# Chunk 0 read whole behind a quarter of x, K and V multiplied side by side, first pv unit split in halves

## The chip, the cores and the metric

One Trainium2 chip, eight cores, each running the same program on its own block of 128 tokens. The time is the device time of one execution in microseconds, which is that of the slowest core. Lower is better.

## The reference

A decoder block in float32 on 1024 tokens of width 1024, depth 1:

```python
h = rmsnorm(x, g_mix)
pu, pv, q, k, v, gate_a, gate_b = split(h @ w_in)        # 512, 512, 512, 128, 128, 1024, 1024
y_a = spatial_gating(gelu(pu), gelu(pv), g_sgu, w_s, b_s)  # within chunks of 128 positions, w_s lower-triangular
y_b = swa_sink_attention(q, k, v, sinks, rel_bias)         # 8 heads, 2 kv heads, window 128, sink, T5 bias
x = x + (sigmoid(gate_a) * (y_a @ w_pa) + sigmoid(gate_b) * (y_b @ w_pb)) @ w_out
up = causal_depthwise_conv(rmsnorm(x, g_ffn) @ w_up, w_conv, b_conv)   # width 3, 2 * 2816 channels
x = x + (silu(gate) * val) @ w_down
return rmsnorm(x, g_final)
```

## The kernel before

Each core holds 258 tokens of x transposed (`xt`: 128 partitions x 8 tiles `k` of the width x 258): the 128 of its own, 2 for the convolution, 128 of the block before. All weights come as *units* of 128 x 1024 floats (512 KB), two units to a *chunk* (1 MB), read once, in the order in which TensorE wants them, into a ring of eight chunks, `raw`. The units are numbered: `U_K` 0 and `U_V` 1 (chunk 0), four of q (chunks 1 and 2), four of pv (`U_PV` 6 to 9, chunks 3 and 4), pu, gates, mixers, output, then the feed-forward part.

Nothing schedules at run time. Each engine has its own hand-written instruction queue, and semaphores order the engines among each other.

- The sync queue (`sp`, "SPq" in the profile) issues nearly all loads: half of x, the bias table and its bucket rows, K, the other half of x, V, chunks 1 and 2 (L395 to L402). Then it waits for `s_rrow` (L403), stores the small bias rows to DRAM, and issues chunks 3 to 5, `w_s`, chunk 6, the band read back from DRAM, chunk 7. From chunk 8 on, each load waits until the chunk eight earlier is used.
- VectorE (`dve`) reverses the bucket rows (L633), makes `nsink` (L635) and `h`, x times the gain `g_mix`, tile by tile (L639), then adds the squares of all eight tiles in one reduction (`ssq1`, L642). It copies the multiplied bias rows (`rrow`, L644), makes `h_lo` (L648), and after TensorE's sum over the partitions `msr`, the reciprocal root `r1` and with it `k_sb`, `v_t` and `q_sb`.
- ScalarE (`act`) starts three small loads (b_s, g_sgu, parameters), waits for the gMLP rows from TensorE (`s_gmT`) and copies them (L475, L477), squares x in two halves (`square_x`, L469), makes `h_hi` (L483).
- TensorE (`pe`) runs twelve warm-up matmuls on ones (L931), the gMLP rows (L936, L938), nine more on ones (L940), K's eight matmuls (L916, as each tile of `h` is ready), the bias rows (L946), V's eight, the sums of squares (L953, L955), then q: four units of eight matmuls. A float32 matmul is two records in the profile, so K is 16 of them.

The units of pv and of `w_down` are multiplied in split form, each operand as a high and a low part in a faster float format: ScalarE makes `w_hi` (`hi`, L459), VectorE `w_lo` (`lo`, L613), and TensorE adds three products lo x hi, hi x lo, hi x hi (`product`, L898 to L900). One pv unit is four such products (two halves of the width, two token blocks), and TensorE comes to pv after q and three transposes of `v_t` (L964). It waits for `s_lo`, which counts finished units, and `s_hlo`.

The first normalisation is applied late: K, V and q are multiplied from unnormalised `h` and scaled by `r1` when they are read out of PSUM.

## Time and profile before

| | |
|---|---|
| median of two runs | 242.93 us (231.6 and 254.27) |
| the profiled execution | 232.19 us |
| its span, slowest core (7) | 230.5 us |
| spans of the other cores | 227.8 to 230.1 us |
| TensorE busy | 96% of the span |
| VectorE, ScalarE busy | 51%, 36% |
| HBM to and from the core | 62.61 MB, 272 GB/s |

The profile shows one execution. Its span runs from the first to the last instruction of the slowest core; the profiled execution's own time is 1.7 us longer. Times of rows are counted from the span's start on the core named. A releaser in square brackets is what ended the idle time just before the row.

### The profile page before, as it was taken

To read this page: it belongs to the slowest core of one execution; us is meant where nothing else is said; L and a number is where in the kernel's file an instruction comes from. 1 tells how busy PE (TensorE), PEld (TensorE's weight loads), DVE (VectorE), ACT (ScalarE), POOL (GpSimd) and SP (SyncE) were. 2 spreads that over 40 slices of the span, in tenths; PEclk is the share of its full clock that TensorE was granted. 3 is DMA by queue.
4 is the path that set the end of the run, shared out by engine and by line. 5 is a ranking of instruction groups with operands and counts; after the bars stand their busy time and mean duration, and the time that the engine had idled before them with its cause. 6 is when DMAs were issued, how large, how long until landed. Compare 5 with 4: busy or idle time off the path is not lost.

```text
span 230.5 us, 4205 instructions; the slowest of 8 cores (227.8 to 230.5 us)
## 1 busy us (share of the span) xinstructions
PE 222.2 (96%) x1700; PEld 208.4 (90%) x1700; DVE 116.4 (51%) x284; ACT 83.0 (36%) x181; POOL 3.6 (2%) x13
## 2 busy tenths in 40 slices
PE   8979999999999999999999999999999999999990
PEld 8859987999997999999999999999999999999970
DVE  0278860149950012323367646656664456644853
ACT  2250340633341403001105563464354343546532
POOL 1001010100000000000000000000000000000000
PEclk9999999999999999999999999999999999999998
DMA  5997999999999788979999989999999999960002
GB/s 130 267 278 220 319 317 302 353 336 330 340 330 346 264 300 280 313 240 215 296 319 350 337 318 272 301 320 326 310 327 303 319 336 301 331 230 0 1 0 91
DMA packets 9641, 62.61 MB, mean 272 GB/s; under 512 B 1256, under 2 KB 1549, under 8 KB 2454
## 3 DMA queue, kind: packets, MB, share of 16 engines
q1 hardware_dynamic: 9324, 62.07, 83.5%
q8 instruction: 13, 0.21, 0.4%
q10 hardware_dynamic: 298, 0.27, 0.4%
q14 instruction: 6, 0.05, 0.1%
HBM read 61.81 MB, written 0.54 MB: 271 GB/s over the span
## 4 chain that ended last, share of the span: by engine, by line
PE 85%; DMA 8%; DVE 3%; SPq 1%; ACT 1%; issue 0%; DVEq 0%
PE ps L916 63%; PE aux L898 4%; PE aux L900 4%; PE aux L899 4%; DMA xt<-in_x 4%; DMA raw<-in_weights 3%; PE ps L898 2%; DVE ssq L642 2%; PE ps L900 2%; PE ps L899 2%; PE aux L988 1%; PE aux L1007 1%; PE aux L997 1%; PE ps L1021 1%; DVE w_lo L613 1%; DVE h L639 0%
## 5 line engine op out<-in xcount | busy, mean ns | idle before, releaser
L916 PEld LDWEIGHTS ps<-h2r,raw 128*128 128x128 f32 x640 | 72.9, 191 | 0.7
L916 PE MATMUL ps<-h2r,raw 128*128 128x130 f32 x640 | 73.1, 275 | 0.0
L916 PE MATMUL ps<-h,raw 128*128 128x130 f32 (+1 forms) x480 | 59.8, 284 | 1.4 <-DVE h L639 1.4
L916 PEld LDWEIGHTS ps<-h,raw 128*128 128x128 f32 x480 | 56.6, 191 | 3.4 <-DVE h L639 1.8
L613 DVE TENSOR_TENSOR w_lo<-raw,w_hi 128x1024 fp32r<-128x1024 f32 x26 | 31.6, 1224 | 34.4 <-ACT w_hi L459 34.3
L459 ACT ACTIVATE w_hi<-raw 128x1024 fp32r<-128x1024 f32 x26 | 27.0, 1051 | 7.7 <-DMA raw<-in_weights 7.7
L575 ACT ACTIVATE conv<-conv 128x128 f32<-128x128 f32 x22 | 6.8, 310 | 44.7 <-DVE conv L827 44.7
L827 DVE SCALAR_TENSOR_TENSOR conv<-ps,par,conv 128x128 f32<-128x128 f32 x80 | 22.4, 343 | 0.0
L898 PE MATMUL aux<-w_hi,f_lo 128*128 128x512 f32 x44 | 18.1, 412 | 0.0
L899 PE MATMUL aux<-w_lo,f_hi 128*128 128x512 f32 x44 | 17.3, 394 | 0.0
L900 PE MATMUL aux<-w_hi,f_hi 128*128 128x512 f32 x44 | 17.3, 394 | 0.0
L569 ACT ACTIVATE conv<-ps,par 128x128 f32<-128x128 f32 x40 | 15.8, 445 | 1.0 <-PE ps L916 1.0
L916 PE MATMUL ps<-mrg,raw 128*128 128x130 f32 x128 | 14.5, 275 | 0.0
L916 PEld LDWEIGHTS ps<-mrg,raw 128*128 128x128 f32 x128 | 14.4, 190 | 0.0
L711 DVE TENSOR_TENSOR gate<-ps,r 128x260 f32<-128x260 f32 x8 | 3.4, 424 | 17.2 <-PE ps L916 17.2
L552 ACT ACTIVATE sq<-xn 128x260 f32<-128x260 f32 x4 | 1.7, 421 | 25.2 <-DVE xn L780 25.2
L900 PEld LDWEIGHTS aux<-w_hi,f_hi 128*128 128x128 f32 x44 | 8.3, 188 | 2.0
L899 PEld LDWEIGHTS aux<-w_lo,f_hi 128*128 128x128 f32 x44 | 8.3, 188 | 1.6
L898 PEld LDWEIGHTS aux<-w_hi,f_lo 128*128 128x128 f32 x44 | 8.3, 188 | 1.6
L916 PE MATMUL ps<-yt,raw 128*128 128x130 f32 x64 | 7.8, 275 | 0.0
L841 DVE TENSOR_TENSOR conv<-conv 128x128 f32<-128x128 f32 x22 | 6.4, 292 | 2.7 <-ACT conv L575 0.4
L916 PE MATMUL ps<-yb,raw 128*128 128x130 f32 x64 | 7.8, 275 | 0.0
(147 smaller groups left out, 190.1 us busy)
## 6 DMA issues: line engine op xcount, KB each, us to landing
raw<-in_weights SPq DMA_DIRECT2D x55, 1024.0 KB, 9.2
xt<-in_x SPq DMA_DIRECT2D x2, 516.0 KB, 7.6
raw<-in_weights SPq DMA_DIRECT2D x2, 512.0 KB, 9.7
band<-band_rows SPq DMA_DIRECT2D x1, 1024.0 KB
gfin<-in_g_final SPq DMA_DIRECT2D x1, 512.0 KB, 9.5
out_dram<-outbuf SPq DMA_DIRECT2D x1, 352.0 KB, 2.8
wsT<-in_w_s SPq DMA_DIRECT2D x1, 256.0 KB, 13.2
out_dram<-outbuf ACTq DMA_DIRECT2D x1, 160.0 KB, 2.7
```

The costliest lines, as they stand in the source:

```text
L459: act.activation(w_hi[:, i % RING, :], raw_of(SPLIT[i]), ACT.Copy).then_inc(s_hi, 1)
L569: act.activation(conv[:, p % NC_BUF, e, :], up_of(p)[:, e, HALO:TOK], ACT.Identity, scale=par[:, w + 2:w + 3], bias=par[:, w + 3:w + 4]).t ...
L575: act.activation(t, t, ACT.Silu).then_inc(s_si, 1)
L613: dve.tensor_tensor(w_lo[:, i % RING, :], raw_of(SPLIT[i]), w_hi[:, i % RING, :].bitcast(F32), ALU.subtract).then_inc(s_lo, 1)
L642: dve.tensor_reduce(ssq1[:, :], sq[:, :, :].rearrange("p k n -> p n k"), AX_X, ALU.add).then_inc(s_ssq, 1)
L711: dve.tensor_tensor(dst, pair_of(job), over2(r1[:, P:EXT]), ALU.mult).then_inc(done, 1)
L827: op = dve.scalar_tensor_tensor(out=c, in0=up_of(p)[:, e, tap:tap + P], scalar=par[:, w:w + 1], in1=c, op0=ALU.mult, op1=ALU.add)
L841: dve.tensor_tensor(c[:, 0, :], c[:, 0, :], c[:, 1, :], ALU.mult).then_inc(s_f, 1)
L898: pe.matmul(dst, s_lo_ap, m_hi_ap, start=first, stop=False)
L899: pe.matmul(dst, s_hi_ap, m_lo_ap, start=False, stop=False)
L900: return pe.matmul(dst, s_hi_ap, m_hi_ap, start=False, stop=last)
L916: mm = pe.matmul(dst, w_tile(u, at0 + k), acts[:, k, cols], start=k == 0, stop=k == kn - 1)
```

## The change

Five things are edited.

- **Loads.** x comes in three parts, tiles 0 and 1, 2 and 3, 4 to 7 (`XB`); K and V come as one load of the whole chunk 0 (`WB`), issued behind the first part of x. The bias table and bucket rows come behind the second part. ScalarE's queue starts the load of the parameters first in place of last.
- **Squares and h.** The reduction of the squares is done in three parts (`fold_x`, tiles 0 and 1, 2 and 3, 4 to 7) and two additions, between the multiplications by the gain (`gain_x`). ScalarE squares the first part ahead of its wait for the gMLP rows, the other two behind it.
- **K and V.** `keys_values` multiplies the tiles of both units in pairs: K's tiles 0 and 1, V's tiles 0 and 1, and so on, into their two PSUM banks. The gMLP rows stand behind the first such pair, the bias rows behind the second.
- **Warm-up.** Eleven matmuls on ones at the start in place of twelve, and none after the gMLP rows in place of nine.
- **First pv unit.** `w_hi` and `w_lo` of the first split unit are made in two column halves with semaphores of their own, and TensorE waits for each half.

```diff
--- before.py
+++ after.py
@@ -47,8 +47,9 @@
 EXT = P + TOK
 OWN = EXT - P
 PREV = OWN - P
-XPARTS = 2
-XK = KD // XPARTS
+XB = (0, 2, 4, 8)
+WB = (0, 8)
+SUMB = (0, 2, 4, 8)
 RC = 3 * P - 1
 NROW = RC + 1
 RB = 3
@@ -97,8 +98,7 @@
 SPLIT = [U_PV + i for i in range(KA)] + [DOWN[i] for i in range(NF)]
 SPLIT_AT = {u: i for i, u in enumerate(SPLIT)}
 SPLIT_LAG = 2
-WARMUP = 12
-WARMUP2 = 9
+WARMUP = 11
 RING = 5
 SLOTS = 4
 NC_BUF = 3
@@ -241,11 +241,13 @@
         s_raw = [sem(f"raw_loaded{i}") for i in range(RAW)]
         s_hi = sem("unit_hi_made")
         s_lo = sem("unit_lo_made")
+        s_hi_half = sem("first_unit_half_hi_made")
+        s_lo_half = sem("first_unit_half_lo_made")
         s_unit = sem("unit_multiplied")
         s_par = sem("params_loaded")
-        s_x = [sem(f"x_loaded{i}") for i in range(XPARTS)]
+        s_x = [sem(f"x_loaded{i}") for i in range(len(XB) - 1)]
         s_rb = sem("bias_table_loaded")
-        s_kv = [sem("k_weights_loaded"), sem("v_weights_loaded")]
+        s_kv = [sem(f"kv_weights_loaded{i}") for i in range(len(WB) - 1)]
         s_gmlp = sem("gmlp_rows_loaded")
         s_ws = sem("w_s_loaded")
         s_gmT = sem("gmlp_rows_spread")
@@ -264,6 +266,7 @@
         s_hlo = sem("h_lo_made")
         s_sq = sem("x_squared")
         s_ssq = sem("x_squares_added")
+        s_part = sem("x_squares_folded")
         s_sum = sem("x_squares_summed")
         s_ms = sem("mean_square_ready")
         s_rc = sem("rsqrt1_ready")
@@ -392,12 +395,19 @@
                 sp.dma_start(raw[:, c % RAW, :, :], weights[c]).then_inc(s_raw[c % RAW], 16)
 
 
-            sp.dma_start(xt[:, 0:XK, :], x[:, 0:XK, :]).then_inc(s_x[0], 16)
+            def load_x(i):
+                sp.dma_start(xt[:, XB[i]:XB[i + 1], :], x[:, XB[i]:XB[i + 1], :]).then_inc(s_x[i], 16)
+
+            def load_kv(i):
+                cols = slice(WB[i] * P, WB[i + 1] * P)
+                sp.dma_start(raw[:, 0, :, cols], weights[0, :, :, cols]).then_inc(s_kv[i], 16)
+
+            load_x(0)
+            load_kv(0)
+            load_x(1)
             sp.dma_start(rb[0:NBUCKET, :], rel_bias).then_inc(s_rb, 16)
             sp.dma_start(brow[0:NBUCKET + 1, :], bucket_rows).then_inc(s_rb, 16)
-            sp.dma_start(raw[:, 0, U_K, :], weights[0, :, U_K, :]).then_inc(s_kv[U_K], 16)
-            sp.dma_start(xt[:, XK:KD, :], x[:, XK:KD, :]).then_inc(s_x[1], 16)
-            sp.dma_start(raw[:, 0, U_V, :], weights[0, :, U_V, :]).then_inc(s_kv[U_V], 16)
+            load_x(2)
             load(1)
             load(2)
             sp.wait_ge(s_rrow, 1)
@@ -456,26 +466,31 @@
                     landed(act, SPLIT[i])
                     if i >= RING:
                         act.wait_ge(s_unit, SPLIT[i - RING] + 1)
+                    if i == 0:
+                        act.activation(w_hi[:, 0, 0:AW], raw_of(SPLIT[0])[:, 0:AW], ACT.Copy).then_inc(s_hi_half, 1)
+                        act.activation(w_hi[:, 0, AW:D], raw_of(SPLIT[0])[:, AW:D], ACT.Copy).then_inc(s_hi, 1)
+                        continue
                     act.activation(w_hi[:, i % RING, :], raw_of(SPLIT[i]), ACT.Copy).then_inc(s_hi, 1)
 
 
+            act.dma_start(par[:, :], params).then_inc(s_par, 16)
             act.dma_start(bs_row[0:1, :], b_s.rearrange("(o g) n -> o (g n)", o=1)).then_inc(s_gmlp, 16)
             act.dma_start(gs_row[0:KA, :], g_sgu.rearrange("(g n) -> g n", g=KA)).then_inc(s_gmlp, 16)
-            act.dma_start(par[:, :], params).then_inc(s_par, 16)
 
             def square_x(i):
-                ks = slice(i * XK, (i + 1) * XK)
+                ks = slice(XB[i], XB[i + 1])
                 act.wait_ge(s_x[i], 16)
                 act.activation(sq[:, ks, :], xt[:, ks, :], ACT.Square, scale=RMS).then_inc(s_sq, 1)
 
             act.wait_ge(s_one, 1)
             act.activation(one[:, :], one[:, :], ACT.Sqrt)
+            square_x(0)
             act.wait_ge(s_gmT, 1)
             for b, bank in enumerate((S1, R1)):
                 act.activation(bs_bc[:, 2 * b:2 * b + 2, :],
                                aux[:, bank, 0:2 * TOK].rearrange("p (g n) -> p g n", g=2), ACT.Copy)
             act.activation(gs_col[:, :], aux[:, S1, 2 * TOK:2 * TOK + KA], ACT.Copy).then_inc(s_gmc, 1)
-            for i in range(XPARTS):
+            for i in range(1, len(XB) - 1):
                 square_x(i)
             for half in range(2):
                 ks = slice(half * KD // 2, (half + 1) * KD // 2)
@@ -609,6 +624,14 @@
             def lo(first, end):
 
                 for i in range(first, end):
+                    if i == 0:
+                        dve.wait_ge(s_hi_half, 1)
+                        dve.tensor_tensor(w_lo[:, 0, 0:AW], raw_of(SPLIT[0])[:, 0:AW], w_hi[:, 0, 0:AW].bitcast(F32),
+                                          ALU.subtract).then_inc(s_lo_half, 1)
+                        dve.wait_ge(s_hi, 1)
+                        dve.tensor_tensor(w_lo[:, 0, AW:D], raw_of(SPLIT[0])[:, AW:D], w_hi[:, 0, AW:D].bitcast(F32),
+                                          ALU.subtract).then_inc(s_lo, 1)
+                        continue
                     dve.wait_ge(s_hi, i + 1)
                     dve.tensor_tensor(w_lo[:, i % RING, :], raw_of(SPLIT[i]), w_hi[:, i % RING, :].bitcast(F32),
                                       ALU.subtract).then_inc(s_lo, 1)
@@ -629,17 +652,36 @@
                 dve.wait_ge(done, 1)
 
             dve.memset(one[:, :], 1.0).then_inc(s_one, 1)
+            dve.wait_ge(s_par, 16)
+            dve.tensor_scalar(nsink[:, :], par[:, C_SINK:C_SINK + NS], -1.0, None, ALU.mult)
+
+            def gain_x(first, end):
+
+                for k in range(first, end):
+                    if k in XB:
+                        dve.wait_ge(s_x[XB.index(k)], 16)
+                    dve.tensor_scalar(h[:, k, :], xt[:, k, :], par[:, C_GMIX + k:C_GMIX + k + 1], None,
+                                      ALU.mult).then_inc(s_h, 1)
+
+            def fold_x(n, dst, done):
+
+                ks = slice(SUMB[n], SUMB[n + 1])
+                dve.wait_ge(s_sq, XB.index(SUMB[n + 1]))
+                dve.tensor_reduce(dst, sq[:, ks, :].rearrange("p k n -> p n k"), AX_X, ALU.add).then_inc(done, 1)
+
+            gain_x(0, 2)
             dve.wait_ge(s_rb, 32)
             dve.tensor_copy(brow_r[0:NBUCKET + 1, ::-1], brow[0:NBUCKET + 1, :]).then_inc(s_br, 1)
-            dve.wait_ge(s_par, 16)
-            dve.tensor_scalar(nsink[:, :], par[:, C_SINK:C_SINK + NS], -1.0, None, ALU.mult)
-            for k in range(KD):
-                if k % XK == 0:
-                    dve.wait_ge(s_x[k // XK], 16)
-                dve.tensor_scalar(h[:, k, :], xt[:, k, :], par[:, C_GMIX + k:C_GMIX + k + 1], None,
-                                  ALU.mult).then_inc(s_h, 1)
-            dve.wait_ge(s_sq, XPARTS)
-            dve.tensor_reduce(ssq1[:, :], sq[:, :, :].rearrange("p k n -> p n k"), AX_X, ALU.add).then_inc(s_ssq, 1)
+            fold_x(0, ssq1[:, :], s_part)
+            gain_x(2, 4)
+            fold_x(1, msr[:, :], s_part)
+            dve.wait_ge(s_part, 2)
+            dve.tensor_tensor(ssq1[:, :], ssq1[:, :], msr[:, :], ALU.add).then_inc(s_part, 1)
+            gain_x(4, KD)
+            dve.wait_ge(s_part, 3)
+            fold_x(2, msr[:, :], s_part)
+            dve.wait_ge(s_part, 4)
+            dve.tensor_tensor(ssq1[:, :], ssq1[:, :], msr[:, :], ALU.add).then_inc(s_ssq, 1)
             dve.wait_ge(s_bm, 1)
             dve.tensor_copy(rrow[0:NROW // RB, :], aux[0:NROW // RB, BIAS, 0:RB * NH]).then_inc(s_rrow, 1)
             for half in range(2):
@@ -930,24 +972,34 @@
             for _ in range(WARMUP):
                 pe.matmul(aux[:, VT, 0:P], ones[:, :], ones[:, :], start=True, stop=True)
 
+            def keys_values(first, end):
+
+                if first in WB:
+                    pe.wait_ge(s_kv[WB.index(first)], 16)
+                for u, job in ((U_K, "k"), (U_V, "v")):
+                    for k in range(first, end):
+                        if u == U_K:
+                            pe.wait_ge(s_h, k + 1)
+                        mm = pe.matmul(ps[:, slot(job), 0:EXT], w_tile(u, k), h[:, k, :], start=k == 0, stop=k == KD - 1)
+                    if end == KD:
+                        mm.then_inc(s_unit, 1)
+
+            keys_values(0, 2)
             pe.wait_ge(s_const, 5)
             pe.wait_ge(s_gmlp, 32)
             for b, bank in enumerate((S1, R1)):
                 pe.matmul(aux[:, bank, 0:2 * TOK], ones[0:1, :], bs_row[0:1, 2 * b * TOK:2 * (b + 1) * TOK],
                           start=True, stop=True)
             pe.transpose(aux[:, S1, 2 * TOK:2 * TOK + KA], gs_row[0:KA, :], ident[0:KA, 0:KA]).then_inc(s_gmT, 1)
-            for _ in range(WARMUP2):
-                pe.matmul(aux[:, VT, 0:P], ones[:, :], ones[:, :], start=True, stop=True)
-            pe.wait_ge(s_kv[0], 16)
-            tile(U_K, ps[:, slot("k"), 0:EXT], h, slice(0, EXT), ready=s_h).then_inc(s_unit, 1)
+            keys_values(2, 4)
             pe.wait_ge(s_rb, 32)
             pe.wait_ge(s_br, 1)
             for e in range(RB):
                 mm = pe.matmul(aux[0:NROW // RB, BIAS, e * NH:(e + 1) * NH], brow_r[0:NBUCKET + 1, e:NROW:RB],
                                rb[0:NBUCKET + 1, :], start=True, stop=True)
             mm.then_inc(s_bm, 1)
-            pe.wait_ge(s_kv[1], 16)
-            tile(U_V, ps[:, slot("v"), 0:EXT], h, slice(0, EXT)).then_inc(s_unit, 1)
+            for k in range(4, KD, 2):
+                keys_values(k, k + 2)
             pe.wait_ge(s_gmc, 1)
             pe.wait_ge(s_ssq, 1)
             pe.matmul(aux[:, R1, 0:EXT], ones[:, :], ssq1[:, :], start=True, stop=True)
@@ -968,10 +1020,13 @@
             open_slot("pv0")
             open_slot("pv1")
             for i in range(KA):
-                pe.wait_ge(s_lo, i + 1)
-                if i == 0:
+                if i:
+                    pe.wait_ge(s_lo, i + 1)
+                else:
                     pe.wait_ge(s_hlo, 2)
                 for k2 in range(2):
+                    if i == 0:
+                        pe.wait_ge(*((s_lo, 1) if k2 else (s_lo_half, 1)))
                     k = 2 * i + k2
                     cols_w = slice(k2 * AW, (k2 + 1) * AW)
                     for b in range(2):
```

## Rows read from the trace of the kernel before

**Rows 1.** The page: busy time of TensorE, and GB/s in the 40 slices.

```profile
PE 222.2 (96%) x1700; PEld 208.4 (90%) x1700; DVE 116.4 (51%) x284; ACT 83.0 (36%) x181; POOL 3.6 (2%) x13
...
GB/s 130 267 278 220 319 317 302 353 336 330 340 330 346 264 300 280 313 240 215 296 319 350 337 318 272 301 320 326 310 327 303 319 336 301 331 230 0 1 0 91
```

**Rows 2.** Spans and mean granted TensorE clock of three cores.

```profile
core 1: 230.1 us, clock 0.999
...
core 4: 227.9 us, clock 0.996
...
core 7: 230.5 us, clock 0.996
```

**Rows 3.** Chain of core 7 in order of time: start, us, what.

```profile
12.79 1.15 DVE h L639 x4
13.94 3.86 DVE ssq L642
...
18.29 7.80 DMA raw<-in_weights
...
27.20 1.24 DVE w_lo L613
...
28.68 0.47 PE ps L898
```

**Rows 4.** Core 4, timeline: start, us, engine, what, count, idle before and its releaser.

```profile
9.36 3.76 PE L916 MATMUL ps<-h,raw 128*128 128x258 f32 x16 [0.54 <-DMA raw<-in_weights]
...
10.71 1.15 DVE L639 TENSOR_SCALAR h<-xt,par 128x258 f32<-128x258 f32 x4 [3.09 <-DMA xt<-in_x]
...
18.59 7.39 PE L916 MATMUL ps<-h,raw 128*128 128x130 f32 x64
...
26.16 0.47 PE L898 MATMUL ps<-w_hi,h_lo 128*128 128x512 f32 x1
```

**Rows 5.** Core 1, timeline: sync queue, ScalarE, TensorE.

```profile
16.33 1.38 SPq L392 DMA_DIRECT2D raw<-in_weights  x3
...
24.87 2.00 ACT L459 ACTIVATE w_hi<-raw 128x1024 fp32r<-128x1024 f32 x2 [5.02 <-DMA raw<-in_weights]
...
27.44 0.47 PE L898 MATMUL ps<-w_hi,h_lo 128*128 128x512 f32 x1 [0.93 <-DVE w_lo L613]
```

**Rows 6.** Core 7, timeline: gMLP rows and second warm-up.

```profile
6.47 1.36 PE L936 MATMUL aux<-gv,ones 1*128 1x260 f32 x4
...
7.76 2.28 PE L940 MATMUL aux<-ones 128*128 128x128 f32 x18
```

**Rows 7.** Core 7, the two warm-ups: duration ns min/median/max, first and last start.

```profile
L931 PE MATMUL aux<-ones x24: 420/421/579, 1.0 to 6.1; 128*128 128x128 f32 x24
...
L940 PE MATMUL aux<-ones x18: 274/275/377, 7.8 to 9.8; 128*128 128x128 f32 x18
```

**Rows 8.** Windows at the end, core 6, then 7: busy us, PEclk, DMA.

```profile
222.00:223.00 1.00, 0.38 (x2) 0.00 (x0) 0.48 (x1) 0.59 (x2) 0.00 (x0) 1.00 0.00 0
...
224.00:225.00 1.00, 0.00 (x0) 0.00 (x0) 0.59 (x1) 0.55 (x1) 0.00 (x0) 0.75 0.00 0
...
224.00:225.00 1.00, 0.98 (x5) 0.45 (x3) 0.66 (x2) 0.30 (x2) 0.00 (x0) 1.00 0.00 0
...
228.00:229.00 1.00, 0.00 (x0) 0.00 (x0) 0.00 (x0) 0.00 (x0) 0.00 (x0) 0.90 0.94 361
```

**Rows 9.** Core 7, timeline: ScalarE and VectorE up to v_t.

```profile
7.87 0.67 ACT L475 ACTIVATE bs_bc<-aux 128x260 f32<-128x260 f32 x2 [4.34 <-PE aux L938]
...
8.48 1.07 ACT L469 ACTIVATE sq<-xt 128x1032 f32<-128x1032 f32 x1
...
17.82 2.33 DVE L648 TENSOR_TENSOR h_lo<-h,h_hi 128x1024 fp32r<-128x1024 f32 x2
...
25.29 0.42 DVE L659 TENSOR_TENSOR v_t<-ps,r 128x258 f32<-128x258 f32 x1
```

## The prediction

> **What bounds the kernel now.** I read the page first. TensorE is busy 96% of the span [rows 1], so only the order of its work and the few gaps in it can matter, and the gaps lie at the start. The spans of the cores differ [rows 2], and the chain of core 7, the slowest, says where [rows 3]: it waits for x until 12.79, then goes through the multiplication by the gain, the reduction of the squares (3.86 us) and, by way of the small `rrow` copy for which the sync queue waits, to the load of chunk 3, issued at 18.29 and landed 7.80 later. Splitting its first unit follows, and the first pv matmul starts at 28.68. Behind it TensorE leads. So I take the start of pv as the hinge. From it to the end core 7 needs 230.5 - 28.68 = 201.8, core 4 227.9 - 26.16 = 201.7, core 1 230.1 - 27.44 = 202.7 [rows 2 to 5]. A microsecond at pv's start is a microsecond at the end, and the metric takes the slowest core.
>
> What sets pv's start differs by core. On core 4, TensorE waits for K's weights until 9.36 and then runs through K, bias rows, V and the sums: q starts 9.23 later, pv 7.57 after that [rows 4]. On core 1 TensorE comes to pv 0.93 too early: chunk 3, issued at 16.33, is split from 24.87 [rows 5].
>
> **The change, part by part.** The rest of the kernel is untouched, so three times move: T0, at which chunk 0 has landed and K and V can start; the arrival of TensorE at pv; the arrival of pv's first operand.
>
> T0. Ahead of K's last byte stood 516 KB of x, 50 KB of small tables and 512 KB of K, with 102 KB of parameters beside them: 1.18 MB, there at 9.36, which is 138 KB per us from the first issue at 0.8. Ahead of x's last byte stood 1.70 MB, there at 10.71 [rows 4]. The change puts a quarter of x and the whole chunk ahead, with the parameters 1.38 MB. Between the two points that gives 9.36 + 1.35 x 0.20/0.52 = 9.9; the tables and the half rows of K no longer break into it, and I take 9.6. Bounds: 10.8 if all of it goes at 138, and 8.4 if half of it goes at the 267 of the page's second slice [rows 1]. The last half of x is behind 0.5 MB more: at 0.27 MB per us 1.8 later, some 12.5, on core 7 14.6.
>
> TensorE's queue from T0. K and V take as many matmuls as before, only interleaved: nothing. Bias rows and sums are the same. The second warm-up (9 calls) is gone; it stood in a wait and gives nothing back. But the gMLP rows, done before K arrived, now stand behind the first quarter of K and V, so behind T0. That block goes from 6.47 to 7.76 on core 7 [rows 6]: +1.2 (0.5 to 2.2). So q starts at 9.6 + 9.2 + 1.2 = 20.0 and TensorE is at pv at 20.0 + 7.6 = 27.6, at full clock.
>
> The clock. The first warm-up's 128-column matmuls take 421 ns, the second's 274 at the same shape [rows 7], at little more than half the spacing (18 in 2.28) [rows 6]. The first ran at 1.2 GHz, the second at 2.4, and the engine had been idle before the first. It had to work from 1.0 until after 6.1 on core 7 to rise. At the other end the granted clock falls again: on core 6 the last matmul ends at 222.4 and the clock falls within 224 to 225; on core 7 the last ends at 225.0 and the clock is full until late in 228 to 229 [rows 8]. So a rest of 2 to 4 us is followed by 1.2 GHz. With eleven warm-ups, which end near 5.9 (22 records at 0.22 from 1.05), and nothing to do until T0, the engine now rests 3.7 us. I expect most cores, the slowest among them, to start K and V at half clock and to stay there for 3 to 6 us; half of that is lost: 1.5 to 3.0, and I take 2.5 for the slowest core. The lower bound is zero, if the clock holds. TensorE is then at pv at 30.1.
>
> The Trainium skill ("TensorE: Matmul & The Clock Gate", "HAM oscillation — how this bites in real kernels") speaks against the change here: bursts of matmuls that wait long on a DMA each start cold. By it the loss belongs in the sum; if a wait cost only its own length, TensorE would be at pv at 27.6. The end of this trace agrees with the page.
>
> VectorE, ScalarE and the sync queue. ScalarE now squares the first quarter and then waits for the gMLP rows; its other squares are queued behind that wait, and behind them VectorE's second fold, the gains of k = 4 to 7 and all up to `rrow`. In order: T0 9.6; first quarter of K and V, 8 records at 3.76/16 = 0.235 [rows 4], 1.9, at half clock 3.7, until 13.3; gMLP rows until 15.3; ScalarE's copies 0.7 and a quarter's square 0.5, until 16.6 [rows 9]; fold of two tiles, 3.86/4 = 1.0, and an addition 0.4, until 18.1; gains 1.15; fold of four tiles 1.9; addition 0.4, until 21.7 with handoffs; `rrow` and the issue of its store 0.6. Chunk 3 is issued at 22.3, where it was at 16.3 to 18.3. TensorE itself comes to the sums at 9.6 + 10.4 - 0.8 + 2.5 = 21.7, so they wait for nobody; but the split reduction, worth 3.9 - 2.4 = 1.5 once x is in, is spent in the wait for the gMLP rows. The queue runs dry meanwhile (it dipped to 220 GB/s in the fourth slice before, with the issue at 18.29 [rows 1]), so I take a landing 7.2 after the issue, a little under core 7's 7.8; bounds 6.5 and 8.5, the latter core 1's [rows 3, 5]. Landed: 29.5.
>
> Splitting in halves. A whole unit takes ScalarE 1.0 and VectorE 1.24 [rows 3, 5], a half 0.5 and 0.6: pv's operand is there 1.2 and 0.3 of handoffs after the landing, where it was 2.6. That is a gain of 1.1 wherever chunk 3 is late. Operand: 31.0. The second half is ready before the first six matmuls are through, or costs some tenths.
>
> VectorE must still do `h_lo` (2.33) between `rrow` and `msr`; from its end to v_t's it was 5.6, of which some was waiting [rows 9]. That makes 21.9 + 2.3 + 5 = 29.2, and the transposes of v_t are wanted at 29.6: hidden, by little; what it is late, it costs. The reversed bias table is copied on VectorE ahead of the gains of k = 2 and 3, near 12.4, where TensorE wants them at 15: nothing. The parameters moved to the head of ScalarE's queue: nothing, T0 is later. Band, w_s and chunks 4 to 7 are issued 4 to 6 later; TensorE wants chunk 4 after two more units of pv and chunk 5 after all 48 products of it, and the page names no wait of TensorE for a DMA there: nothing.
>
> Sum for the slowest core: pv starts at the later of 30.1 and 31.0, so 31.0, against 28.68: +2.3. Span 230.5 + 2.3 = 232.8; with the 1.7 that this execution has outside its span (232.19 - 230.5) 234.5, and 0.1 for the second half: 234.6. The profiled execution lies 0.3% above the lower of the two runs (231.6); their median, 242.93, is half way to a run of 254.27 that nothing in this profile explains, and I forecast beside 231.6 and 232.19.
>
> **Rivals.** (A) The forecast, 234.6; with T0, clock and landing towards their bounds 233 to 236.5.
> (B) The clock holds, and chunk 0 in whole rows is there early. Then each step above comes 2.4 to 3.4 earlier, chunk 3 is issued at 19 to 20, and pv starts at 27.6 to 28.6: 231.1 to 232.1, no change. For it: core 7 kept its clock for 3.8 us after its last matmul, as long as the rest that I expect [rows 8]. Against: all eight cores must do so, and core 6 did not.
> (C) Slower by over 2%: the clock, once down, does not come back while TensorE is fed K and V in quarters with waits between. If it stays low from T0 to q the loss is up to 10.4 and the time 242. It decides from pv at 33.3, so from 3.2 lost beyond the 2.5, which is 6.4 more of work at half clock. For it: the new queue has waits inside. Against: the clock rose in the old start, and on core 7 the wait for x until 12.79 did not bring it down, as its mean granted clock of 0.996 shows [rows 2, 3].
> (D) The change saves what its words say: a wait for x. But core 4 waits for K's weights and not for x; of the three cores only core 7 has x in its chain. At best it draws level with core 1, whose pv waits for chunk 3: 230.1 + 1.7 = 231.8 [rows 2].
>
> **Chances.** A 0.62, B 0.18, C 0.13, D 0.05, the rest for a larger gain. Two per cent is 4.6 us, about what a measurement of this kernel can tell from no change. Faster by that asks for pv at 24, so T0 near 6 at full clock: 0.03. Slower by that: C and the tail of A, 0.15. Same: 0.82. The range takes A, B's upper part and the edge of C: 231.3 to 237.5.
>
> **What would show it.** Right: TensorE idle from about 6 to 9.6; the first 258-column records of K and V at nearly twice their 0.235 on most cores; the gMLP rows behind them; chunk 3 issued after 20; pv later than 28.68 on the slowest core, and 201.8 from there to the end. Wrong: K and V at full speed from the first; chunk 0 in before 8.4; ScalarE not held by the gMLP rows; a wait of TensorE for a DMA after pv.

## The result, and the profile after

The change makes the kernel slower: the ratio to the kernel before is 1.0212, 95% interval [1.0171, 1.0252]. That it is slower is clear of the noise; whether by more or by less than 2% is not. Eleven executions have a median of 237.82 us, against 232.6 for ten of the kernel before. The profiled execution took 235.34, the fastest of the eleven; eight of them lie between 237.5 and 238.2. In some executions of either kernel, near 255 to 260, some cores had a lower granted clock for most of the span; these are in no ratio, and three experiments met so many of them that they have none.

The page first: busy time, granted clock and GB/s in 40 slices of 5.84 us.

```profile
PE 223.5 (96%) x1680; PEld 208.3 (89%) x1680; DVE 116.6 (50%) x289; ACT 83.4 (36%) x183; POOL 3.6 (2%) x13
...
PEclk9758999999999999999999999999999999999997
...
GB/s 138 234 346 32 268 291 334 319 338 328 332 358 328 356 254 302 303 267 231 247 327 372 351 288 275 334 278 349 296 304 339 300 331 303 321 253 3 1 0 90
```

TensorE is as busy as before in share [rows 1], but it was granted half of its clock for much of the second to fourth slice, and the fourth slice moves 32 GB/s where it moved 220, as chunk 3 is issued late. The slowest and the fastest core:

```profile
core 4: 233.6 us, clock 0.972
core 5: 230.3 us, clock 0.987
```

The chain of core 4, start and us: it is TensorE from 9.31 on. Where it led over x, the reduction and the load of chunk 3 before [rows 3], no step between K and pv is now anything but TensorE.

```profile
1.22 8.05 DMA raw<-in_weights
9.31 3.81 PE ps L983 x8
...
24.49 7.25 PE ps L958 x64
```

Core 4 in order of time; L983 is K and V, L991 the gMLP rows, L490 ScalarE's copies of them, L670 a fold, L686 `rrow`, L395 chunks 3 to 5, L958 q, L470 and L629 the first half of the first pv unit, L940 the first pv matmul.

```profile
1.05 4.73 PE L973 MATMUL aux<-ones 128*128 128x128 f32 x22 [1.05 <-POOL ones L437]
...
9.31 3.81 PE L983 MATMUL ps<-h,raw 128*128 128x258 f32 x8 [3.53 <-DMA raw<-in_weights]
...
13.05 2.10 PE L991 MATMUL aux<-gv,ones 1*128 1x260 f32 x4
...
15.19 0.67 ACT L490 ACTIVATE bs_bc<-aux 128x260 f32<-128x260 f32 x2 [9.23 <-PE aux L993]
...
16.48 0.69 DVE L670 TENSOR_REDUCE msr<-sq 128x258 f32<-128x516 f32 x1 [2.47 <-ACT sq L483]
...
20.94 0.18 DVE L686 COPY rrow<-aux 128x24 f32<-128x24 f32 x1
...
21.52 1.38 SPq L395 DMA_DIRECT2D raw<-in_weights  x3
...
24.35 7.39 PE L958 MATMUL ps<-h,raw 128*128 128x130 f32 x64
...
28.89 0.63 ACT L470 ACTIVATE w_hi<-raw 128x512 fp32r<-128x512 f32 x1 [3.48 <-DMA raw<-in_weights]
...
29.84 0.68 DVE L629 TENSOR_TENSOR w_lo<-raw,w_hi 128x512 fp32r<-128x512 f32 x1
...
31.83 0.47 PE L940 MATMUL ps<-w_hi,h_lo 128*128 128x512 f32 x1
```

And the same core's windows: start and end, length, busy us of TensorE, its weight loads, VectorE, ScalarE and GpSimd with the number of instructions, then the granted clock (1.00 is 2.4 GHz, 0.50 is 1.2), the DMA share and GB/s.

```profile
8.00:10.00 2.00, 0.69 (x2) 0.60 (x3) 0.00 (x0) 0.00 (x0) 0.00 (x0) 0.68 1.03 227
...
14.00:16.00 2.00, 2.00 (x6) 1.38 (x5) 0.01 (x1) 0.81 (x4) 0.00 (x0) 0.50 0.85 315
...
18.00:20.00 2.00, 2.00 (x10) 1.32 (x8) 2.00 (x4) 1.41 (x2) 0.00 (x0) 0.76 0.05 20
```

Chunk 0 is in at 9.31. TensorE has rested for 3.53 us, its clock falls within 8 to 10, and it comes back only within 18 to 20, after 10.2 us. The eight records of K's and V's first quarter take 3.81, so 0.476 each where they took 0.235 [rows 4], and the gMLP rows 2.10. q starts 15.04 after K's first matmul; on core 4 before it was 9.23 [rows 4]. Core 5, whose clock was down from 9.2 to 12.6 only, needs 12.13:

```profile
8.85 3.55 PE L983 MATMUL ps<-h,raw 128*128 128x258 f32 x8 [2.86 <-DMA raw<-in_weights]
...
20.98 7.39 PE L958 MATMUL ps<-h,raw 128*128 128x130 f32 x64
...
28.45 0.47 PE L940 MATMUL ps<-w_hi,h_lo 128*128 128x512 f32 x1
```

```profile
8.00:10.00 2.00, 1.15 (x3) 0.97 (x4) 0.00 (x0) 0.00 (x0) 0.00 (x0) 0.79 1.03 298
...
12.00:14.00 2.00, 2.00 (x8) 1.36 (x8) 0.00 (x0) 0.38 (x2) 0.00 (x0) 0.86 1.04 328
```

From pv to the end both take what they took before: 233.6 - 31.83 = 201.8, and 230.3 - 28.45 = 201.8. The clock fell on all eight cores. It stayed down for 10.2 us on four of them, for 6.8 on one and for 3.4 on three.

### The profile page after: what moved, and what is told of

It reads as the page before. It is cut to its first block, busy times and chain, and to the rows that moved or that the text cites. A ratio compares the mean times of both kernels' runs of the same rounds, so it can differ in the third digit from the quotient of the medians.

```text
span 233.6 us, 4173 instructions; the slowest of 8 cores (230.3 to 233.6 us)
## 1 busy us (share of the span) xinstructions
PE 223.5 (96%) x1680; PEld 208.3 (89%) x1680; DVE 116.6 (50%) x289; ACT 83.4 (36%) x183; POOL 3.6 (2%) x13
## 4 chain that ended last, share of the span: by engine, by line
PE 94%; DMA 3%; DVE 1%; ACT 0%; SPq 0%; issue 0%; DVEq 0%
PE ps L958 65%; PE ps L983 5%; PE aux L940 4%; PE aux L942 4%; PE aux L941 4%; DMA raw<-in_weights 3%; PE ps L940 2%; PE ps L942 2%; PE ps L941 2%; PE aux L991 1%; PE aux L1043 1%; PE aux L1062 1%; PE aux L1052 1%; PE ps L1076 1%; PE aux L998 0%; PE aux L1151 0%
## 5 line engine op out<-in xcount | busy, mean ns | idle before, releaser
L958 PEld LDWEIGHTS ps<-h2r,raw 128*128 128x128 f32 x640 | 72.9, 190 | 0.7
L958 PE MATMUL ps<-h2r,raw 128*128 128x130 f32 x640 | 73.1, 275 | 0.0
L958 PE MATMUL ps<-h,raw 128*128 128x130 f32 x448 | 52.1, 276 | 0.0
L958 PEld LDWEIGHTS ps<-h,raw 128*128 128x128 f32 x448 | 50.7, 190 | 0.8 <-issue 0.8
L636 DVE TENSOR_TENSOR w_lo<-raw,w_hi 128x1024 fp32r<-128x1024 f32 x25 | 30.4, 1224 | 35.1 <-ACT w_hi L473 35.1
L473 ACT ACTIVATE w_hi<-raw 128x1024 fp32r<-128x1024 f32 x25 | 26.1, 1051 | 5.2 <-DMA raw<-in_weights 5.2
L940 PE MATMUL aux<-w_hi,f_lo 128*128 128x512 f32 x44 | 18.1, 412 | 0.0
L983 PE MATMUL ps<-h,raw 128*128 128x258 f32 x32 | 11.4, 521 | 3.5 <-DMA raw<-in_weights 3.5
L958 PE MATMUL ps<-mrg,raw 128*128 128x130 f32 x128 | 14.5, 274 | 0.0
L958 PEld LDWEIGHTS ps<-mrg,raw 128*128 128x128 f32 x128 | 14.4, 190 | 0.0
L983 PEld LDWEIGHTS ps<-h,raw 128*128 128x128 f32 x32 | 8.0, 259 | 5.6 <-DMA raw<-in_weights 3.7
L753 DVE TENSOR_TENSOR gate<-ps,r 128x260 f32<-128x260 f32 x8 | 3.4, 424 | 17.2 <-PE ps L958 17.2
L940 PEld LDWEIGHTS aux<-w_hi,f_lo 128*128 128x128 f32 x44 | 8.3, 188 | 1.6
```

The lines of the kernel that those rows point to most:

```text
L473: act.activation(w_hi[:, i % RING, :], raw_of(SPLIT[i]), ACT.Copy).then_inc(s_hi, 1)
L636: dve.tensor_tensor(w_lo[:, i % RING, :], raw_of(SPLIT[i]), w_hi[:, i % RING, :].bitcast(F32), ALU.subtract).then_inc(s_lo, 1)
L753: dve.tensor_tensor(dst, pair_of(job), over2(r1[:, P:EXT]), ALU.mult).then_inc(done, 1)
L940: pe.matmul(dst, s_lo_ap, m_hi_ap, start=first, stop=False)
L958: mm = pe.matmul(dst, w_tile(u, at0 + k), acts[:, k, cols], start=k == 0, stop=k == kn - 1)
L983: mm = pe.matmul(ps[:, slot(job), 0:EXT], w_tile(u, k), h[:, k, :], start=k == 0, stop=k == KD - 1)
```

## The experiments

Ratios are to the kernel before, measured on the same chip, with 95% intervals.

**1. Warm-ups until chunk 0 is there.**

```diff
-WARMUP = 11
+WARMUP = 25
```

> The changed kernel with 25 warm-up matmuls in place of 11, so that TensorE works until chunk 0 is there. Clock theory (the loss is time at half clock after the rest): the granted clock stays full from about 4 to 8 us on in all cores, the first quarter of K and V takes 2.0 in place of 3.8, q starts near 20.5 and pv near 28.5 on every core, time near 232 (ratio to before 1.00). Order theory (the loss is the gMLP rows and the late chunk 3 behind them): the clock changes little, pv stays at 30 to 32, time 235 to 237.

Ratio 1.0037 [0.9998, 1.0076]. On seven cores the granted clock is full from its first rise until after the last matmul, q starts at 19.1 to 20.4 and pv at 26.6 to 27.9. Core 0:

```profile
8.60 2.01 PE L983 MATMUL ps<-h,raw 128*128 128x258 f32 x8 [0.20 <-DMA raw<-in_weights]
...
19.09 7.39 PE L958 MATMUL ps<-h,raw 128*128 128x130 f32 x64
...
26.56 0.47 PE L940 MATMUL ps<-w_hi,h_lo 128*128 128x512 f32 x1
```

q comes 10.49 after K: the 9.2 of before and the gMLP rows. That is the order's own price, and it was in my sum at 10.4. Over the seven cores it is 10.4 to 11.7, as some of them wait up to 1.3 us for the second part of x, which now stands behind the whole chunk; I had put no such wait into the sum. Order and late x together are worth at most the 0.4% of this ratio, and the clock the rest of the 2.1%. Core 6 shows that a long rest is not needed: here the one-partition rows were followed by 1.39 us of waiting for `h`, the clock fell within 14 to 16, and pv came at 31.0. It does not follow each time: core 2 waited 1.27 us in the same place and kept its clock. Core 6:

```profile
10.64 1.14 PE L991 MATMUL aux<-gv,ones 1*128 1x260 f32 x4
...
13.18 2.79 PE L983 MATMUL ps<-h,raw 128*128 128x258 f32 x8 [1.39 <-DVE h L663]
```

```profile
14.00:16.00 2.00, 2.00 (x7) 1.13 (x5) 1.99 (x6) 2.00 (x3) 0.00 (x0) 0.56 0.98 348
```

In the kernel before, core 7 waited as long between full-row matmuls, and its clock held:

```profile
13.20 2.01 PE L916 MATMUL ps<-h,raw 128*128 128x258 f32 x8 [1.41 <-DVE h L639]
```

**2. Sixteen warm-ups**, in the same line.

> The changed kernel with 16 warm-ups in place of 11, which end at 7 to 8.3 in place of 5.9. Late-clock theory: every core's clock is raised at least once before K; the rest ahead of K is 1 to 2 us; the gMLP rows between the quarters can still bring the clock down on some cores, for 3.4 to 7 us. Time between that of 25 warm-ups (1.004) and of 11 (1.021): ratio 1.006 to 1.015, and no execution above 237. If the slow executions have another cause, the ratio stays at 1.018 to 1.024.

1.0057 [1.0026, 1.0087]: between the two, but at the lower edge of what I expected. The ratio leaves out the two longest of the nine executions, 236.98 and 237.3, and one of them misses my bound of 237. They have no trace; their slowest core has a mean granted clock of 0.964, that of the core whose clock was down for 13.7 us in the first repeat of experiment 11. So they look like the effect itself, and the ratio makes it too small: the mean of all nine is 233.9, 1.0% above the kernel before. In the trace cores 2 and 5 lost the clock, the others kept it, core 3 through a rest of 3.0 us.

**3. The gMLP rows back in front of K and V.**

```diff
-            keys_values(0, 2)
             pe.wait_ge(s_const, 5)
             pe.wait_ge(s_gmlp, 32)
...
+            keys_values(0, 2)
             keys_values(2, 4)
```

> The changed kernel with the gMLP rows back in front of the first quarter of K and V, so in the wait for chunk 0; eleven warm-ups. Low-work theory (rows that use one partition, and the bias rows, hardly count as work for the clock, so they break the recovery): K and V now run on without them up to the bias rows, the clock is back 3 to 7 us after K starts on all cores and not after 9 to 10, q starts at 20 to 22, pv at 28 to 29.5, time 232 to 233.5. Rest theory (only the rest ahead of K counts): the clock is back as late as before, up to 18.9 or later, and only the 1.2 to 2 us of the rows are saved: time 234.5 to 236.

1.0085 [1.0052, 1.0117]. On six cores the clock is down when K starts, on cores 2 and 4 it falls within half a us of it, but on all it is up by 15.1 at the latest, and no core is later than 29.4 at pv. The low-work theory has it; the time is near the upper end of its range, for the rows themselves now start only at 7.7 to 8.8, as their small load stands behind the parameters:

```profile
8.84 2.06 PE L990 MATMUL aux<-gv,ones 1*128 1x260 f32 x4 [3.48 <-DMA gv<-in_g_sgu]
...
10.84 5.62 PE L983 MATMUL ps<-h,raw 128*128 128x258 f32 x16
```

```profile
14.00:16.00 2.00, 2.00 (x9) 1.72 (x8) 2.00 (x4) 1.77 (x2) 0.00 (x0) 0.84 0.95 320
```

This is core 5, the latest at pv. TensorE rested as long ahead of the rows (3.48) as the changed kernel does ahead of K, so it is not the rest alone that keeps the clock down.

**4. The same, and five matmuls on full rows where the gMLP rows had stood.**

```diff
+            keys_values(0, 2)
+            for _ in range(5):
+                pe.matmul(aux[:, VT, 0:P], ones[:, :], ones[:, :], start=True, stop=True)
             keys_values(2, 4)
```

> As the kernel with the gMLP rows in front, and in their old place behind the first quarter of K and V five 128-column matmuls on full rows, about as long. Low-work theory: the clock comes back within 3 to 7 us of K's start although something stands between the quarters; q is later than in the kernel without them by 1.3 to 2.1, time 233.5 to 235. If anything between the quarters delays the clock, whatever it is, the clock comes back after 9 to 10 us as in the changed kernel and the time is 235 to 237.

1.0171 [1.0137, 1.0205]: 0.9% or 2.0 us above the kernel without the five, about their time at half clock (1.78 on the slowest core). The median, 235.62, is above the 233.5 to 235 of the low-work theory and in the range of its rival, so the time does not decide for it; the trace does, though it is the shortest of the four executions. No core's clock was down for more than 6.8 us. On the slowest core it came back while they ran or right behind them:

```profile
10.99 3.81 PE L983 MATMUL ps<-h,raw 128*128 128x258 f32 x8
14.59 1.78 PE L995 MATMUL aux<-ones 128*128 128x128 f32 x10
```

```profile
14.00:16.00 2.00, 2.00 (x11) 1.81 (x11) 2.00 (x6) 1.73 (x3) 0.00 (x0) 0.59 0.96 340
16.00:18.00 2.00, 2.00 (x12) 1.54 (x10) 1.78 (x2) 0.52 (x1) 0.00 (x0) 1.00 0.61 258
```

In this trace the block delays q by its length but not the clock: K started at 10.99 and the clock was full before 16, where core 4 of the changed kernel needed from 9.31 to nearly 19 with the thin rows in that place.

**5. Thin warm-ups in the kernel before.**

```diff
             for _ in range(WARMUP2):
-                pe.matmul(aux[:, VT, 0:P], ones[:, :], ones[:, :], start=True, stop=True)
+                pe.matmul(aux[:, VT, 0:P], ones[0:1, :], ones[0:1, :], start=True, stop=True)
```

> The kernel before with its nine warm-ups behind the gMLP rows cut to one partition (of a vector of ones in place of 128 rows): the same instructions in the same time, but a 128th of the array's work. If the clock goes by how long TensorE is busy, nothing changes: full clock throughout, ratio 1.000. If thin matmuls hardly count as work, it is as if the warm-ups were gone: the clock falls on all cores between 7 and 10.5 and is back by 12.9 to 14.5, q starts at 20 to 21.7 in place of 18.6 to 20.5, ratio 1.004 to 1.010.

1.0042 [1.0027, 1.0057]. The clock fell on all eight cores. Core 1, TensorE alone and then its windows:

```profile
6.99 2.55 PE L940 MATMUL aux<-ones 1*128 1x128 f32 x18
9.46 6.78 PE L916 MATMUL ps<-h,raw 128*128 128x258 f32 x16
```

```profile
8.00:10.00 2.00, 2.00 (x13) 1.74 (x12) 0.00 (x0) 0.84 (x1) 0.00 (x0) 0.70 1.15 272
10.00:12.00 2.00, 2.00 (x6) 1.57 (x5) 1.77 (x5) 1.77 (x2) 0.00 (x0) 0.50 0.87 172
12.00:14.00 2.00, 2.00 (x6) 1.54 (x6) 2.00 (x1) 1.19 (x2) 0.00 (x0) 0.50 0.96 295
14.00:16.00 2.00, 2.00 (x7) 1.47 (x5) 1.23 (x1) 0.00 (x0) 0.00 (x0) 0.59 0.97 360
```

TensorE is busy for 2.00 of 2.00 us in each window, and the clock falls within 8 to 10 and is back within 14 to 16. The only thing changed is how many partitions the nine calls use: with 128 the clock held on all eight cores, with one it held on none. So these one-partition matmuls did not hold the clock up, however busy the engine looks. The Trainium skill ("TensorE: Matmul & The Clock Gate", "What's actually happening") has the clock set by how busy TensorE has been recently; this trace agrees only if a matmul on one partition counts there for less than one on 128, for in the profile TensorE is as busy with the thin ones.

**6. The kernel before without its nine warm-ups.**

```diff
-            for _ in range(WARMUP2):
-                pe.matmul(aux[:, VT, 0:P], ones[:, :], ones[:, :], start=True, stop=True)
```

> The kernel before without its nine warm-ups behind the gMLP rows, twelve in front kept. Clock theory: TensorE rests 1.7 us behind rows that hardly count as work, so the clock falls on several cores at K's start or in it, comes back 3 to 7 us later because K runs without breaks, and the slowest core loses 1 to 2.5: ratio 1.004 to 1.010. Rival: a rest of 1.7 us is too short to matter; ratio 1.000 and full clock throughout.

No ratio; the profiled execution took 232.74, beside 231.06 to 232.27 for four of the kernel before. Its trace shows the clock falling on all cores and back by 14.5, q at 19.8 to 21.7, as where the nine were thin. What this costs is not measured.

Experiments 3 to 6 give 32 traced cores on which no thin rows stand between the first pieces of K and V, and on none did a fall of the clock last more than 6.8 us (on two of them it was first up at 14.0). In the three traces of the changed kernel (this one and the repeats of experiment 11) a fall lasted 10.2 to 17.1 us on eight of 24 cores.

**7. The old front of TensorE's queue in the changed kernel**, first with the changed loads, then with ScalarE's loads in their old order too.

```diff
-            keys_values(0, 2)
             pe.wait_ge(s_const, 5)
...
+            for _ in range(9):
+                pe.matmul(aux[:, VT, 0:P], ones[:, :], ones[:, :], start=True, stop=True)
+            keys_values(0, 2)
             keys_values(2, 4)
```

```diff
-            act.dma_start(par[:, :], params).then_inc(s_par, 16)
             act.dma_start(bs_row[0:1, :], b_s.rearrange("(o g) n -> o (g n)", o=1)).then_inc(s_gmlp, 16)
             act.dma_start(gs_row[0:KA, :], g_sgu.rearrange("(g n) -> g n", g=KA)).then_inc(s_gmlp, 16)
+            act.dma_start(par[:, :], params).then_inc(s_par, 16)
```

> The changed kernel with the old front of TensorE's queue: gMLP rows behind the eleven warm-ups, nine more warm-ups behind them, then the quarters of K and V. Clock theory: the granted clock never falls between its rise and the last matmul on any core; q starts 9.5 after K, near 18.8, pv near 26.5; the ratio to before is 0.995 to 1.002, so the loss of the change is all in what this puts back. Rival: the whole chunk in place of K alone and the later x cost something of their own; then K starts late or q starts more than 10 after K, and the ratio stays above 1.005.

> The changed kernel with the old front of TensorE's queue and, this time, ScalarE's small loads in their old order too (gMLP rows before the parameters; with the parameters first the rows came at 7.3 to 9.0 and TensorE rested for them). Clock theory: the rows are there by 6.5, the clock stays full on all cores, q starts 9.5 after K, near 18.8, and the ratio to before is 0.995 to 1.002. Rival, a cost of the loads themselves (whole chunk, late x): q more than 10 after K, ratio above 1.005.

The first has no ratio; its one time, 236.16, is near the changed kernel's and not the draw that I expected. In its trace the rows' load lands at 7.3 to 9.0, TensorE rests for it, the clock falls on six cores and on the other two is not up before 13.7. The second: 1.0137 [1.0087, 1.0187], so my expectation of a draw was wrong here too, and the loads do cost something. The parameters, third on ScalarE's queue, are now overtaken by the whole chunk 0. Core 1, VectorE and TensorE:

```profile
10.65 0.17 DVE L656 TENSOR_SCALAR nsink<-par 128x10 f32<-128x10 f32 x1 [9.73 <-DMA par<-in_params]
...
11.23 5.41 PE L983 MATMUL ps<-h,raw 128*128 128x258 f32 x16 [1.96 <-DVE h L663]
```

VectorE waits for them until 10.65, and K starts at 11.23, where it had started at 9.36 on core 4 [rows 4]. Core 6, where they came at 9.3 and the clock held, has q at 19.07 and pv at 26.55, in a span of 228.3: no worse than before. In these traces one of the two small loads was late behind the chunk: with the rows first, the parameters came at 9.3 to 10.9; with the parameters first, the rows at 7.3 to 9.0.

**8. Halves alone, in the kernel before** (the edits to `hi`, `lo` and the pv loop of the change, nothing else).

> The kernel before with the first pv unit split in halves and nothing else. My price for the halves: 1.1 us off the operand's way, so pv starts up to 0.9 earlier on cores that wait for it and nothing changes on the others; time 0.2 to 0.9 lower, ratio 0.996 to 0.999. Rival: TensorE's own queue bounds the slowest core, ratio 1.000. The other rival, that the second half comes late, would give a wait inside the first unit and a ratio above 1.000.

1.0012 [0.9985, 1.0039]: nothing to be measured, as the first rival has it. The mechanism is there, since pv comes 7.5 after q on all eight cores, and none waits for its operand as core 1 did for 0.93 [rows 5]; but the slowest core is late in q (20.46), not in the operand.

**9. Chunk 3 issued early, in the kernel before**, alone and with the halves.

```diff
             load(2)
+            load(3)
             sp.wait_ge(s_rrow, 1)
...
-            for c in range(3, 6):
+            for c in range(4, 6):
```

> The kernel before with the load of chunk 3 issued ahead of the sync queue's wait for the bias rows. It is issued near 7 and lands by 21 to 22, so pv no longer waits for its operand: the first pv matmul comes 7.5 to 7.8 after q's start on all cores, 0.9 earlier on three cores of eight. If the operand sets the slowest core, ratio 0.996 to 0.999; if TensorE's own queue does (q itself late), 1.000.

> The kernel before with chunk 3 issued ahead of the wait for the bias rows and the first pv unit in halves. pv starts 7.5 after q on all cores and never waits for its operand, which has been there for 1 to 3 us; so the halves give nothing more, and the time moves only where the operand was last: ratio 0.995 to 0.999, or 1.000 if q's start on the slowest core sets the time.

Alone it has no ratio (one time, 231.51). With the halves: 0.999 [0.9957, 1.0023]. In its trace seven cores have pv at 25.7 to 27.2 and one, late in K (10.05) and in q (20.73), at 28.2. It is no slower and not measurably faster.

**10. Two attempts at a faster front.** Both take the gMLP rows first, chunk 0 in two loads and chunk 3 early; the second adds ScalarE's old load order and eight full-row matmuls behind the first quarter.

```diff
-WB = (0, 8)
+WB = (0, 2, 8)
...
             load_kv(0)
+            load_kv(1)
             load_x(1)
```

> The changed kernel with three edits: gMLP rows in front of K and V, chunk 0 in two loads (the first quarter of its columns, then the rest), chunk 3 issued ahead of the wait for the bias rows. The first quarter of K and V (256 KB behind 258 KB of x) should be in near 7, so TensorE rests little and the clock stays up or falls briefly; the rest of chunk 0 is in near 10, q starts at 17.5 to 19, pv at 25 to 26.5: ratio 0.990 to 0.997. If the clock falls in the gaps between the quarters, the ratio is 1.000 to 1.008.

> Built on the findings: gMLP loads and rows first, chunk 0 in two loads, the first quarter of K and V, then eight warm-up matmuls on full rows in the wait for the rest of chunk 0, chunk 3 issued ahead of the bias rows' wait. If the clock then stays full, q starts at 17.5 to 18.5 and pv at 25 to 26: ratio to before 0.990 to 0.997. If the last half of x, now behind 2.2 MB, is what ends last, the kernel only draws level: 0.998 to 1.003. If the clock falls all the same, above 1.005.

1.0205 [1.0165, 1.0245] and 1.0165 [1.0121, 1.0209], where I had expected a gain from the first. K does start early, at 6.4 to 9.1, and it gains nothing, since the second part of x is behind the whole chunk. Core 6 of the second, TensorE:

```profile
14.81 3.01 PE L985 MATMUL ps<-h,raw 128*128 128x258 f32 x8 [4.20 <-DVE h L665]
```

4.20 us of waiting for `h`, with the clock down soon after and pv at 32.61. On the one core of the first whose clock held, pv came at 26.45, no earlier than on the best cores of the kernel before (26.0 to 26.2).

**11. The changed kernel itself, twice more**, to catch one of its common executions near 237.8.

> The changed kernel, unaltered, once more. Late-clock theory: its slowest core starts q at 24 to 28 and pv at 32 to 35, with K and V at half clock nearly to their end, span 234 to 236.5; everything from pv to the end takes 201.8 as ever. Rival: the slow cores lose their time elsewhere, in a wait for a DMA behind pv; then pv starts at 28 to 32 as in the first trace and the rest takes over 204.

> The same once more: a second chance to catch a core with a span of 236. Same numbers as for the first repeat.

236.72 and 237.82. The second caught it. Its core 7, span 236.1:

```profile
9.38 3.81 PE L983 MATMUL ps<-h,raw 128*128 128x258 f32 x8 [4.16 <-DMA raw<-in_weights]
...
13.12 2.10 PE L991 MATMUL aux<-gv,ones 1*128 1x260 f32 x4
...
18.89 1.45 PE L998 MATMUL aux<-rb,u_t 33*128 33x8 f32 x6
...
20.27 5.88 PE L983 MATMUL ps<-h,raw 128*128 128x258 f32 x16
...
26.78 7.39 PE L958 MATMUL ps<-h,raw 128*128 128x130 f32 x64
...
34.26 0.48 PE L940 MATMUL ps<-w_hi,h_lo 128*128 128x512 f32 x1
```

```profile
6.00:8.00 2.00, 0.00 (x0) 0.00 (x0) 0.51 (x2) 0.25 (x1) 0.00 (x0) 0.88 0.93 278
...
22.00:24.00 2.00, 2.00 (x6) 1.54 (x6) 1.47 (x2) 0.00 (x0) 0.00 (x0) 0.50 0.15 23
24.00:26.00 2.00, 2.00 (x10) 1.70 (x9) 0.00 (x0) 0.00 (x0) 0.00 (x0) 0.85 0.86 283
```

The clock falls within 6 to 8 and is back only within 24 to 26, after 17 us: all of the gMLP and bias rows and nearly all of K and V ran at half of it. q starts 17.4 after K, pv at 34.26, and 236.1 - 34.26 = 201.8. The first repeat has a core with the clock back at 23.5 and pv at 33.23. There is a second way to be late: on cores 2 and 4 of the second repeat the eleven warm-ups did not raise the clock at all, and the first record of a full clock comes at 17.5 and 17.2. Their pv, at 31.0 and 30.7, is not the slowest here. The mean clock does not show this case (0.999 and 1.000 on these two cores), as the profile has no record of the clock before its first rise. Of the eight executions near 238, four have a slowest core with a mean clock of 0.956 or 0.957, that of core 7 here; in three it is 0.993, which a late return does not give. Those have no trace. That their warm-ups never raised the clock is likely, but not shown.

## Why the prediction was wrong

I forecast 234.6, and no change within 2%; the median came out at 237.82, just above my range of 231.3 to 237.5, and the ratio at 1.021. The mechanism was right, a rest followed by a stretch at half clock, but not its size.

- **The hinge held.** From pv's start to the end: 201.8 on cores 4 and 5 and on core 7 of the repeat. Nothing behind pv moved.
- **T0 held within its bounds.** 9.6 forecast, 8.5 to 9.3 measured.
- **The order's price held, all but one wait.** 9.2 + 1.2 = 10.4 from K to q at full clock; 10.49 on core 0 of the kernel with 25 warm-ups, and core 5's 12.13 less half of its 3.4 us at half clock, 10.4. Up to 1.3 us of waiting for the second part of x, which experiment 1 shows at full clock, was not in it.
- **The ScalarE, VectorE and sync queue path held**, a little early: `rrow` and chunk 3's issue at 21.52 (22.3 forecast), landing 7.4 later (7.2), the first half of `w_lo` there at 30.5 (31.0). ScalarE did wait for the gMLP rows. Some terms in it erred against each other: a fold of two tiles took 0.69 and not 1.0, half a `w_lo` 0.68 and not 0.6.
- **The clock's size failed.** The step reads: "start K and V at half clock and to stay there for 3 to 6 us; half of that is lost: 1.5 to 3.0, and I take 2.5". It fell as I said, on every core of the profiled execution. It stayed down for 10 us on four cores of the profiled execution (15.04 - 10.4 = 4.6 lost) and 17 us on core 7 of the repeat (17.4 - 10.4 = 7.0 lost). I had taken the time to rise from the first warm-up, which is one unbroken run of full-row matmuls. In the changed kernel the work that should raise the clock is broken by rows on one partition and by the bias rows on 33. Experiment 5 shows that matmuls on one partition do not hold the clock, and experiments 3 and 4 that without them between the quarters it is back within 6.8 us of its fall. With that term at 4.6, TensorE reaches pv at 32.2 (31.83 measured) and not at 30.1; at 7.0, at 34.6 (34.26). TensorE's arrival and not the operand (30.5) then ends last, and the halves are hidden.
- **Rival C came nearer than the forecast.** I gave it 0.13. In the profiled execution pv starts at 31.83 and the time, 235.34, lies inside rival A. In the repeats pv starts at 33.23 and 34.26, about where C decides (33.3), with the clock down nearly to the end of K and V; most executions are as long as the second. By experiments 3 to 5 the thin rows between the quarters kept the clock down, where C had only named waits. The argument against C, that core 7's wait for x had not brought the clock down, was no evidence. In that wait (1.41 us), full-row matmuls stood right before and right behind it; core 6 of experiment 1 waited as long (1.39) behind thin rows, and lost its clock.
- **One execution is not the slowest of eight.** The clock falls and returns at other moments on each core, under the same program. The time is that of the worst of eight, and it varies from one execution to the next; my 3 to 6 us rested on one core of one execution.
- **"The parameters moved to the head: nothing"** was right as a sum but is no free edit: in experiment 7, with the parameters last again, K starts at 9.9 to 11.5 in place of 8.5 to 9.3.

What stays open: what the bias rows alone do to the clock (they were not varied), why the small load of the parameters lands between 4.1 and 6.1 us from core to core in the same execution, and what the slowest core did in the three executions near 238 whose mean clock was 0.993.

## What to carry to other kernels

Warm-up matmuls placed in a wait are not idle filler: count what stands between the last full-row matmul and the next one, and treat matmuls on one partition as part of that gap. Put thin work where the engine would wait anyway, ahead of the filler, and not between the pieces of the work that has to raise the clock. And an earlier start on a quarter was worth nothing here, as the next quarter of x, 258 KB, queued behind the 768 KB that were left of the chunk; the queue's order decides that, not the split.

## What the hardware showed that I had not expected

- Nine matmuls on one partition, in about the same time (18 records in 2.55 us on core 1, 2.28 on core 7 before [rows 6]), let the clock fall on eight cores of eight; on 128 partitions they kept it on all.
- Eleven warm-ups, some 5 us of full-row matmuls from 1.05 on, raised the clock on all cores of the profiled execution and on six of eight in the second repeat.
- In the changed kernel the clock stayed down for 3 to 17 us, and for how long differs between the cores of one execution.
- The reduction of 2 tiles of squares took 0.69 us, that of 4 1.96, that of 8 3.86 [rows 3]. The two small ones cost less than in proportion, and yet three folds and two additions of 0.43 cost 4.2 in all, more than the one reduction that they replace.
- ScalarE and VectorE take 0.63 and 0.68 for half a unit, where a whole one took 1.0 and 1.24 [rows 3, 5].
